# A two-layer hybrid decoder step: new recurrent states moved behind the masked decays, states times C in 32-column parts, final norm in token rows

### What does this kernel compute?

```python
xdt = chunk(x.astype(jnp.float32) * dt[..., None])
decay = jnp.exp(jnp.where(causal[:, :, None, None], seg, -jnp.inf))   # masked decays
cb = jnp.einsum('bclgn,bcsgn->bclsg', cc, bc).astype(jnp.float32)
y_diag = jnp.einsum('bclsgr,bcsgrp->bclgrp', cb[..., None] * decay, xdt)
states = jnp.einsum('bclgn,bclgrp->bcgrpn', bc, xdt * to_end[..., None])
h_new = h * d_c[..., None, None] + s_c                                # new states
y_off = jnp.einsum('bclgn,bcgrpn->bclgrp', cc, h_prev) * jnp.exp(a_cs)[..., None]
...
y_prompt = rmsnorm(hp, final_norm); y_sample = rmsnorm(hs, final_norm)
```

### Which lines change?

State-space stage. (1) VectorE makes 4 of a group's 16 new states (bank 7) at the start of the next group, then `times_z`, and the other 12 after the next group's `m_ready`; the `side_low` that stood there comes after the prompt output. (2) The `four` copies go to ScalarE. (3) The states times C are made the other way round: C's 32 sample columns are stationary and `h0_t` moves, 256 columns at a time, into four 32-row parts of bank 6 (4 products a tile in the place of 8). ScalarE copies both tiles' 128 x 512 result to `r_rows`, and 4 products with a constant 0/1 matrix pick each sequence's own tokens. (4) A fourth buffer `h0_3`; POOL loads tile 3 before the groups, and stores and loads tiles in pairs. (5) Filling is 8, 2, 6, 3, 3, 2.

End. TensorE turns x itself into token rows, six of eight tiles before the last addition to x; ScalarE squares each row with a running sum; VectorE scales with the row's factor and a broadcast copy of the gains; three DMAs.

Start. The vectors' DMAs are issued ahead of `small` and `pick`; TensorE and VectorE handle them before the bias products; the first turn waits for `square` and x alone.

```diff
@@ constants
-    pick = (i[:, None] % TS // NT == 2 * (i[:, None] // TS) + np.arange(2)[None]).astype(f)
+    pick = np.zeros((P, 2 + 2 * TS), f)
+    pick[:, 0:2] = i[:, None] % TS // NT == 2 * (i[:, None] // TS) + np.arange(2)[None]
+    for half in range(2):
+        own = (i[:, None] % TS == j[None]) & (j[None] // NT == 4 * half + i[:, None] // TS)
+        pick[:, 2 + half * TS:2 + half * TS + TS] = own
@@ VectorE, state-space stage
                 for g in range(G):
-                    wait(dve, ssd_turned, l, g + 1)
                     if g:
                         wait(dve, state_product, l, g)
+                        new_state(g - 1, 3)
+                        dve.drain()
+                        times_z(g - 1)
+                    wait(dve, ssd_turned, l, g + 1)
...
-                    if g:
-                        times_z(g - 1)
...
-                    if g and g % 2 == 0:
-                        side_low(3 * g - 1)
+                    if g:
+                        new_states(g - 1)
...
                     if g % 2:
                         side_low(3 * g)
+                    elif g:
+                        side_low(3 * g - 1)
                     if g + 1 < G:
                         decays(g + 1)
@@ ScalarE, state-space stage
+                    turned_state(2 * g)
+                    side(3 * g + 1)
+                    if g % 2 == 0:
+                        side_high(3 * g + 1)
+                    turned_state(2 * g + 1)
+                    if g == 0:
+                        wait(act, conv_done_out, l, 32)
+                    wait(act, r_product, l, g + 1)
+                    act.activation(r_rows[:], ps[:, 6, :].rearrange("p (t c) -> p t c", t=2), ACT.Copy)\
+                        .then_inc(r_ready.sem, 1)
+                    if g + 1 < G:
+                        copies_of_four(g + 1)
+                        decay_exps(g + 1)
+                    side(3 * g + 2)
@@ TensorE, state-space stage
+                    def state_rows(t):
+                        wait(pe, h0_t_ready, l, 2 * g + t + 1)
+                        of_part = h0_t[:].rearrange("p (f j) c -> p j f c", j=4)
+                        for j in range(4):
+                            last = pe.matmul(ps[TS * j:TS * j + TS, 6, t * 256:(t + 1) * 256], fc[:, TP:T], of_part[:, j],
+                                             start=True, stop=True)
+                        return last
...
+                    filled = fill(filled, 2)
                     wait(pe, m_ready, l, g + 1)
...
+                        wait(pe, state_read, l, 4 * g - 1)
+                    turn_state(2 * g)
+                    filled = fill(filled, 6)
+                    if g:
                         wait(pe, state_read, l, 4 * g)
+                    state_rows(0)
+                    turn_state(2 * g + 1)
+                    filled = fill(filled, 3)
+                    state_rows(1).then_inc(r_product.sem, 1)
+                    filled = fill(filled, 3)
+                    wait(pe, r_ready, l, g + 1)
                     for t in range(2):
+                        out = ps[:, 3, 384 + t * TS:384 + (t + 1) * TS]
+                        for f in range(2):
+                            last = pe.matmul(out, r_rows[:, t, f * P:(f + 1) * P], pick[:, 2 + f * TS:2 + (f + 1) * TS],
+                                             start=f == 0, stop=f == 1)
+                    last.then_inc(h0_product.sem, 1)
...
-                    filled = fill(filled, 5)
+                    filled = fill(filled, 2)
@@ POOL
+                    wait(pool, h_new_ready, l, g + 1)
+                    settle(pool)
                     for t in (2 * g, 2 * g + 1):
+                        pool.dma_start(dst, h0[t % 4][:]).then_inc(h_new_out[t % 4].sem, 16)
+                    for t in range(2 * g + 4, min(2 * g + 6, KI)):
+                        wait(pool, h_new_out[t % 4], l, 16 * (t // 4))
                         settle(pool)
+                        state_in(t)
@@ the end, TensorE, ScalarE, VectorE
+            pe.wait_ge(row_evac.sem, DEPTH * row_evac.per + row_evac.credit - 1)
+            for c in range(3):
+                turn_x(range(6), c)
             wait(pe, row_evac, DEPTH, 0)
+            for c in range(3):
+                turn_x((6, 7), c).then_inc(end_turned.sem, 1)
...
+            act.activation(warm[:], eps[:], ACT.Sqrt)
+            act.wait_ge(end_zeroed.sem, 1)
+            for c in range(3):
+                rows_c = P if c < 2 else TS
+                act.wait_ge(end_turned.sem, c + 1)
+                act.activation(y_square[0:rows_c].rearrange("p (k n) -> p k n", k=2), ps[0:rows_c, 2 * c:2 * c + 2, :],
+                               ACT.Square, accum_out=end_stat[0][0:rows_c, c:c + 1])
+                act.drain()
+            act.activation(end_stat[1][:], end_stat[0][:], ACT.Sqrt, bias=eps[:], scale=1.0 / D).then_inc(end_rms.sem, 1)
...
+            dve.reciprocal(end_stat[2][:], end_stat[1][:])
...
+                dve.scalar_tensor_tensor(out=y_out[0:rows_c, c].rearrange("p (k n) -> p k n", k=2),
+                                         in0=ps[0:rows_c, 2 * c:2 * c + 2, :], scalar=end_stat[2][0:rows_c, c:c + 1],
+                                         in1=gain_row[0:rows_c].rearrange("p (k n) -> p k n", k=2),
+                                         op0=ALU.mult, op1=ALU.mult).then_inc(end_scaled.sem, 1)
@@ the start, VectorE
+            dve.wait_ge(vec_turned.sem, 1)
+            take_vectors()
             dve.wait_ge(bias_product.sem, 1)
```

More of the change, by code:

```diff
@@ L245, in trunk @@
     small = place("small", [TS, 6 * TS + NB])
-    pick = place("pick", [P, 2])
+    pick = place("pick", [P, 2 + 2 * TS])
     ident, ones, tri, sgt = (square[:, n, :] for n in range(4))
@@ L320, in trunk @@
     b_normed = r("b_normed", [P, 2, T])
-    y_out = place("y_out", [P, 2, D], at=F_AT)
-    y_out_s = place("y_out_s", [TS, D], at=F_AT + 8192)
+    y_out = place("y_out", [P, 3, D], at=F_AT)
+    y_square = place("y_square", [P, D], at=F_AT + 12288)
+    gain_row = place("gain_row", [P, D], at=R2 + 4 * 10 * T)
+    end_stat = [place(f"end_stat{n}", [P, 3], at=R2 + 32 * n) for n in range(3)]
     r = Plan(R2)
@@ L367, in trunk @@
     assert r.now <= R1 + 33024, r.now - R1
+    r_rows = place("r_rows", [P, 2, 2 * P], at=R1)
+    h0.append(place("h0_3", [P, NB, NS], at=R1 + 2048))
     y_sq = place("y_sq", [P, KI, T], at=R2 + 4 * 1152)
@@ L600, in _ @@
             vectors(0)
+            sp.dma_start(small[:], c_small).then_inc(const_in.sem, 16)
+            sp.dma_start(pick[:], c_pick).then_inc(const_in.sem, 16)
             sp.dma_start(*half_panel(1, ffn1_w13, 0, 0)).then_inc(first_in.sem, 16)
@@ L1455, in decays @@
                 def decays(g):
[L1457 to L1463, removed]
                     wait(dve, sums_in, l, 64 * (g + 1))
@@ L1477, in side_low, with new_state, new_states @@
                     low_unit(q // 2 % 2, m + (M_SIDE + q // 4 + 1))
+                def new_state(g, j):
+                    for tile in (2 * g, 2 * g + 1):
+                        for b in (2 * j, 2 * j + 1):
+                            at = tile % 2 * 256 + b % 2 * NS
+                            last = dve.scalar_tensor_tensor(out=h0[tile % 4][:, b, :], in0=h0[tile % 4][:, b, :],
+                                                            scalar=e_s[g % 2][:, tile % 2, TS + b:TS + b + 1],
+                                                            in1=ps[:, 4 + j, at:at + NS], op0=ALU.mult, op1=ALU.add)
+                    last.then_inc(state_read.sem, 1)
+                def new_states(g):
+                    for j in range(3):
+                        new_state(g, j)
+                    dve.drain().then_inc(h_new_ready.sem, 1)
                 decays(0)
@@ L1547, in _ @@
                     last.then_inc(y_read.sem, 1)
[L1549 to L1568, removed]
+                wait(dve, state_product, l, G)
+                new_state(G - 1, 3)
+                new_states(G - 1)
                 side_low(3 * G - 1)
@@ L1886, in _, with turn_vectors @@
             pe.wait_ge(x_first.sem, 4)
+            def turn_vectors():
+                turn(ps[:, 4, T:T + P], vec_a[:])
+                turn(ps[:, 5, T:T + 80], vec_b[:]).then_inc(vec_turned.sem, 1)
+            pe.wait_ge(vec_in.sem, vec_in.per)
+            turn_vectors()
+            pe.wait_ge(const_in.sem, 32)
             pe.wait_ge(rel_q_ready.sem, 1)
```

139 lines of the change are left out of this document (64 added, 75 removed).

### Where does the old version spend its time?

How to read it: one execution, slowest core, us unless ns; L and a number is a source line. 1 busy time by engine, 2 the same in 40 slices (tenths; PEclk the granted TensorE clock), 3 DMA queues, 4 the chain that set the end, 5 groups by cost and what they waited for, 6 DMA issues and landing times.

```text
span 2132.6 us, 37781 instructions
## 1 busy us (share of the span) xinstructions
PE 1989.8 (93%) x14746; PEld 1899.9 (89%) x14746; DVE 1278.7 (60%) x2045; ACT 878.9 (41%) x1091; POOL 160.4 (8%) x128
## 2 busy tenths in 40 slices
PE   6999999998999999999999998998988999999996
PEld 5999898987888899999999998897978888999996
DVE  3664444678667667665366534447867676676633
ACT  3333333357444533432253234335654445243322
POOL 2000001122111000000000000022111110000000
PEclk9999998999999999999999999989989999999998
DMA  6544464444556454454445446354346655444541
GB/s 189 187 157 158 128 199 134 143 134 128 168 171 195 138 179 154 158 168 162 149 138 172 159 143 185 119 177 135 112 140 178 171 169 161 158 160 158 165 152 69
DMA packets 251746, 331.76 MB, mean 156 GB/s; under 512 B 12494, under 2 KB 222766, under 8 KB 251258
## 3 DMA queue, kind: packets, MB, share of 16 engines
q1 hardware_dynamic: 239320, 288.79, 42.8%
q0 software_dynamic: 11520, 40.36, 6.5%
q10 hardware_dynamic: 776, 0.87, 0.1%
HBM read 305.92 MB, written 26.43 MB: 156 GB/s over the span
## 4 chain that ended last, share of the span: by engine, by line
PE 71%; DVE 11%; issue 10%; ACT 3%; DMA 2%; DVEq 1%; SPq 1%; POOL 1%; POOLq 0%; ACTq 0%
PE ps L1732 20%; PE ps L1734 20%; PE ps L1733 20%; PE ps L1875 3%; PE ps L2205 2%; DVE h L1556 2%; DVE w_lo L1106 2%; ACT w_hi L774 1%; PE ps L2173 1%; PE ps L2213 1%; DVE dec L1508 1%; DVE xdte L1496 1%; DMA w_raw<-in_ffn_w_dram 1%; PE ps L2182 1%; PE ps L2100 1%
## 5 line engine op out<-in xcount | busy, mean ns | idle before, releaser
L1732 PE MATMUL ps<-u_hi,w_hi 128*128 128x288 f32 x2736 | 835.2, 305 | 29.9 <-DVE u_lo L1154 13.7
L1733 PE MATMUL ps<-u_lo,w_hi 128*128 128x288 f32 x2736 | 819.5, 300 | 0.0
L1734 PE MATMUL ps<-u_hi,w_lo 128*128 128x288 f32 x2736 | 816.5, 298 | 0.0
L774 ACT ACTIVATE w_hi<-w_raw 128x2048 fp32r<-128x2048 f32 x233 | 446.1, 1915 | 682.8 <-PE ps L1734 671.4
L1106 DVE TENSOR_TENSOR w_lo<-w_raw,w_hi 128x2048 fp32r<-128x2048 f32 x216 | 494.5, 2289 | 380.4 <-ACT w_hi L774 380.2
L1732 PEld LDWEIGHTS ps<-u_hi,w_hi 128*128 128x128 f32 x2736 | 525.8, 192 | 43.0 <-issue 24.7
L1734 PEld LDWEIGHTS ps<-u_hi,w_lo 128*128 128x128 f32 x2736 | 527.0, 193 | 0.0
L1733 PEld LDWEIGHTS ps<-u_lo,w_hi 128*128 128x128 f32 x2736 | 526.7, 192 | 0.2
L1732 PE MATMUL ps<-h_hi,w_hi 128*128 (+1 forms) x704 | 208.1, 296 | 14.8 <-DVE w_lo L1106 14.8
L1734 PE MATMUL ps<-h_hi,w_lo 128*128 (+1 forms) x704 | 207.4, 295 | 0.0
L1733 PE MATMUL ps<-h_lo,w_hi 128*128 (+1 forms) x704 | 207.3, 294 | 0.0
(11 more groups left out here) (301 smaller groups left out, 2350.9 us busy)
## 6 DMA issues: line engine op xcount, KB each, us to landing
w_raw<-in_ffn_w_dram SPq DMA_DIRECT2D x126, 1024.0 KB, 5.0
w_raw<-in_w_in_dram SPq DMA_DIRECT2D x82, 1024.0 KB, 5.3
out_dram<-h POOLq DMA_DIRECT2D x32, 512.0 KB, 4.2
w_raw<-in_w_ssd_out_dram SPq DMA_DIRECT2D x16, 1024.0 KB, 5.0
h<-in_state_ssm_dram POOLq DMA_DIRECT2D x26, 512.0 KB, 4.8
kv_in<-in_cache_kv_w_dram SPq DMA_DIRECT2D x32, 256.0 KB, 4.3
sums<-decay_sums SPq DMA_DIRECT2D x16, 512.0 KB, 3.9
w_raw<-in_w_o_dram SPq DMA_DIRECT2D x8, 1024.0 KB, 4.9
```

What stands on the lines that cost most here:

```text
L774: act.activation(w_hi[s][:], raw[s][:], ACT.Copy).then_inc(hi_ready[s].sem, 1)
L1732: pe.matmul(out, wh, hi, start=first, stop=False)
L1733: pe.matmul(out, wh, lo, start=False, stop=False)
L1734: return pe.matmul(out, wl, hi, start=False, stop=last)
```

### What were the times without the change?

| | |
|---|---|
| median of three runs | 2134.25 us |
| the profiled execution | 2134.15 us |
| its span, first to last instruction | 2132.6 us |
| TensorE (PE) busy | 1989.8 us, 93% of the span |
| VectorE (DVE) busy | 1278.7 us, 60% |
| ScalarE (ACT) busy | 878.9 us, 41% |
| GpSimd (POOL) busy | 160.4 us, 8% |
| chain that ended last | PE 71%, DVE 11%, issue 10%, ACT 3%, DMA 2% |
| mean granted TensorE clock | 0.966 of full |

### Faster or slower?

Run time went down by 2.6%.

The new kernel takes 2080.11 us (median of 4 runs, 2072.39 to 2084.26), the kernel before 2136.25 beside it: a ratio of 0.974, interval 0.971 to 0.977. The forecast was 2078 in a range of 2060 to 2104. The profiled execution took 2078.1 us, span 2076.5, mean granted clock 0.974.

A forecast was written before the change was run, and what follows sets the result against it. TensorE, busy 93% of the span, was taken to bound the kernel, except at start and end. 2134.15 less 38 (state-space stage), 6 (clock), 12 (end) and 0.7 (start) gave 2078 us, range 2060 to 2104.

The forecast's parts named there:

- a batch, the picks: State-space stage, TensorE: four column-part products of one state tile take 0.6 us, the four picking products of a group 0.95.
- wait for `xdte_s`, even group: State-space stage: TensorE idle 1.4 us because VectorE's list queues behind `times_z`, which waits for silu.
- wait for the second state copy, even group: State-space stage: TensorE waits 1.5 us for ScalarE's copy, silu and rounding, which L2205 covered before.
- odd group, even group: State-space stage, new order: an odd group takes 19.9 us on TensorE alone, an even one 22.8 with two waits.
- a pair before: State-space stage, kernel before: two groups at 23.71 us each, 47.4 us.
- a pair after: State-space stage, new kernel: two groups take 42.7 us, 4.7 saved, 38 us over eight pairs in two layers.
- what the clock gives back, groups 0 to 7: State-space stage: less TensorE waiting recovers part of the lower clock's loss, between 0 and 17 us, taken as 6.
- end: After x is complete: turns, squares, root and scaling issue the last store earlier, gaining 10.9 to 13.1 us, taken as 12.
- start: Kernel start: first product 1.5 to 2 us sooner, but the next unit's DMA ends the chain; 0.7 us kept.
- the clock stays at its upper level: Rival: all 17 us of clock loss come back and the end is at its best, 2064 us; chance 0.13.
- Parts in series: Rival: a batch's column parts run one after another, 2.8 us a batch, 2136 us in all; chance 0.07.
- Waits stay: Rival: VectorE's list stays long, 2.05 us idle in each group, only 26 us gained there, 2095 us; chance 0.18.

The follow-up runs named there:

- experiments two to four: New kernel with twelve new states put back ahead of the xdt chain, 2107.56 us; with the old product of C, 2092.85 us; with each batch issued twice, 2090.69 us.
- the unchanged kernel: The new kernel run again with nothing changed, beside the later silu runs: 2083.23 us, ratio 0.976 to the kernel before.
- the tail experiment: New kernel with ScalarE's squares waiting for only two stores and VectorE rounding the next weights' second half ahead of the wait for `y_inv`: 2083.14 us, ratio 0.976.

### Why was the prediction right, step by step?

| step | forecast | measured |
|---|---|---|
| a batch, the picks | 0.6, 0.95 | 0.57 to 0.64, 0.90 to 0.97 |
| wait for `xdte_s`, even group | 1.4 | 1.38 |
| wait for the second state copy, even group | 1.5 | 1.16 |
| odd group, even group | 19.9, 22.8 | 20.34, 22.86 |
| a pair before | 47.4 | 47.7 |
| a pair after | 42.7 | 43.20 |
| what the clock gives back, groups 0 to 7 | 6 | 12.4 |
| end | 12 | 14.4 |
| start | 0.7 | 1.6 |

*The mechanism held.* Odd groups stand on TensorE alone, even groups on the two waits named, and experiments two to four price the place of the new states at 25 to 29 us and the product at 10 to 15; in the even group the old product filled the wait for ScalarE.

*That the sum came out within a microsecond is luck.* The four terms, 38, 6, 12 and 0.7, make 56.7; what the traces show for them, as worked out below, is 28.1, 12.4, 14.4 and 1.6, which make 56.5. The groups' own work gave ten less than forecast, and the clock, the end and the start gave that much more. A single execution could also have landed elsewhere: those of the unchanged kernel lie between 2066.12 and 2085.95.

*The pair was 0.5 us too short.* A step of filling was costed at 0.41, read inside a run of steps. In the odd group the six steps before a batch take 614.29 - 611.72 = 2.57, not 2.46, and the last three 618.96 - 617.65 = 1.31, not 1.23: a run of filling takes about 0.1 us more where it meets another shape, and the new order has six such runs in a group. The pair before was too short as well: I took the odd group's 23.71 twice, but an even one takes 23.97 at the same clock, so a pair saves 47.7 - 43.2 = 4.5, and eight would be worth 36. Only part of that shows. Behind the first group three pairs stand in a layer, 26.6 us in the two layers. The first group, which I counted like any other, saves 0.7 to 0.8 in each layer, so that 28.1 show: a table load of 1.28 us stands between the two state copies there, before and after, and the wait for the second state copy is now 2.46 us, 1.46 before. The gain of group 7 doesn't show, since group 7 to the first merge is unchanged in sum; new waits came there: ScalarE's squares wait 1.6 us for the last states' stores, and TensorE 3.0 us (layer 0) for weights behind VectorE's `y_part`. I had not foreseen either; the tail experiment shows that undoing them isn't worth anything.

*The lower clock gave back more than the 6 us taken.* The table of windows of the kernel before, group by group, has five groups behind the first one below the full clock, two in layer 0 and three in layer 1. They take 12.4 us more than groups of their kind at 1.00 (23.97 and 23.71, the last two rows). I had taken layer 0's 8.5 us twice for the upper end; in layer 1 the periods over 23.71 make 11.6. In the new kernel's first profile every group behind the first is at 1.00; the first is at 0.87 before and after.

```profile
583.40:610.50 27.10, 24.86 (x191) 23.05 (x190) 19.20 (x58) 11.95 (x20) 4.29 (x6) 0.87 0.65 188
610.50:635.77 25.27, 23.21 (x191) 21.46 (x190) 16.89 (x56) 10.61 (x20) 4.06 (x6) 0.93 0.54 154
1621.27:1648.26 26.99, 24.75 (x191) 22.93 (x190) 19.20 (x58) 11.94 (x20) 4.30 (x6) 0.87 0.66 189
1648.26:1675.13 26.87, 24.80 (x191) 23.06 (x190) 16.89 (x56) 10.61 (x20) 4.30 (x6) 0.87 0.53 150
1675.13:1700.65 25.52, 23.27 (x191) 21.46 (x190) 19.20 (x58) 11.94 (x20) 4.30 (x6) 0.93 0.70 199
635.77:659.74 23.97, 21.73 (x191) 20.10 (x190) 19.19 (x58) 11.94 (x20) 4.53 (x6) 1.00 0.76 217
659.74:683.45 23.71, 21.66 (x191) 20.09 (x190) 16.89 (x56) 10.60 (x20) 4.28 (x6) 1.00 0.59 169
```

The rival "the clock stays at its upper level" gave 2064; the unchanged kernel's execution at a mean clock of 0.982 took 2066.12, with every group from 0 to 7 at 1.00. So the clock that I had made a matter of which case holds changes between executions of one kernel, which I had not seen. Of the 12 us between that execution and the first profile, 6.2 lie in groups 0 to 7; the rest lies outside these groups.

*The end's term was mis-sized.* I kept the 4.5 us behind the last store's start, and it was 2.5. Before, one store of 1 MB was issued at 2127.66, half a microsecond ahead of the last one; now it is two stores of 512 KB, the first begun at 2071.61, 2.4 us ahead. In the DMA view the last store, of 128 KB both times, landed 4.1 us after its issue before and lands after 2.1 now; the 1 MB ahead of it took 4.2. That the earlier and smaller stores shortened the tail is read from these rows, not tested by itself. The turns ran in 2.84 us, between the two bounds, and the table load hid ahead of the last addition. The last store before, then after:

```profile
out_dram<-y_out_s SPq DMA_DIRECT2D x1, 128.0 KB, 4.1
```

```profile
out_dram<-y_out SPq DMA_DIRECT2D x1, 128.0 KB, 2.1
```

*The start.* The transfer of the next unit did end the chain again, but its release came 3.11 us earlier, not a little.

*Parts in series* is refuted by 1.07 us for two batches. The Trainium skill (TensorEngine Tiling (Array Packing), Key Properties) says that a change of the tiling mode drains TensorE; the 0.21 us that a batch costs beside its 0.43 agrees with it, and bounds it, at 32 batches, to 6.7 us of the time. *Waits stay* is refuted by the odd group's 0.07 us of idle time.

### What carries over to other kernels?

Count, for each engine, the list from one signal to the next with the new order; the two waits that this gave were right to 0.4 us. Count the first period by itself: here a table load of 1.28 us stood between the two state copies in group 0 alone, where the wait was 2.46 us against 1.16 in a later group. Price filling by a run with its two ends, not by a step from its middle. After a change, look at the engine that now delivers last in the period: moving one silu by a few instructions was worth another 8 to 12 us, while removing a wait from a list that is itself full (the tail) moved nothing.

### What did the runs show of the hardware?

Single runs of the same program differ by 20 us here, 2066.12 to 2085.95, at mean granted clocks from 0.982 to 0.970, though its waits in the state-space stage are the same in both profiles. A single profile doesn't tell whether an edit changed the clock; the first groups of all profiles, counted by their wait, tell more.

Four products on 32-column parts add 0.43 us behind a batch of the same form; by themselves, between filling, they take 0.64.

A store of 128 KB, issued 0.45 us behind one of 1 MB on the same queue, landed 4.1 us after its issue; with stores of 512 KB ahead of it, the first begun 2.4 us earlier, it landed after 2.1.
